# A hybrid decoder layer on eight cores: VectorE's order in the SSD stage, the S5 stage's layout and order, and six unread matmuls a chunk

## The edit

1. SSD, VectorE: the scaling of the N pieces and the making of the next group's convolution diagonals move behind the step's gating and `hT` update; the copy of the sample halo becomes a function of its own, in the old place.
2. SSD, TensorE: two pieces instead of one stand in front of the sample state's products, and six 512-column products go into the bank that the same chunk's late products overwrite. Nothing reads them.
3. S5's preparation: the weights winu and wglu are loaded during SSD's last tile; ScalarE's table functions stand among its drains of u instead of behind them.
4. S5's GLU: tiles follow positions (512 contiguous columns of x) instead of pairs of offsets within 8; the norm of FFN2 is done tile by tile in this loop, two tiles behind; FFN2's first gate and up weights are loaded behind the last S5 group. The arena is laid out anew for this.

```diff
@@ norm_square
+        if w == 2:
+            act.wait_ge(sem("s5x"), 8 * tt + c + 1)
@@ ffn_load_pool
-        for kc in (0, 4):
...
+        if 4 * f + gi != 4:
+            ffn_load_first(f, gi)
@@ ffn_pe
-                    if gi == 0 and fc == 0 and tt == 0:
-                        pe.wait_ge(sem("nstd"), 10 * f + 5)
+                    if gi == 0 and fc == 0 and tt == 0 and f == 0:
+                        pe.wait_ge(sem("nstd"), 5)
+                    if gi == 0 and fc == 0 and tt == 0 and f:
+                        pe.wait_ge(sem("gsig"), 20)
@@ ssd_pool
+                if k == 4 and g == 3 and c == 0:
+                    s5_weights_pool()
@@ ssd_pe
-                for p in pc[:1]:
+                for p in pc[:2]:
                     ssd_piece(p)
                 b = K - 17 * g - 2
                 if b >= 0:
+                    ssd_filler_pe(K)
                     ssd_sample_state_pe(g, b)
-                for p in pc[1:]:
+                for p in pc[2:]:
...
+    def ssd_filler_pe(K):
+        if K >= 2:
+            pe.wait_ge(sem("gated"), K - 1)
+        for i in range(6):
+            pe.matmul(ps[6 + K % 2][:, 0:512], ident_bf, h[:, i, 0:512], start=True, stop=True)
@@ ssd_dve
-                if k == 4 and c < 2 and g < 3:
-                    ssd_consts_dve(g + 1, c)
+                if k == 4 and c == 0 and g < 3:
+                    ssd_halo_dve(g + 1)
                 for p in pc:
-                    ssd_tail_dve(p)
+                    if p[0] != "N":
+                        ssd_tail_dve(p)
...
+                for p in pc:
+                    if p[0] == "N":
+                        ssd_tail_dve(p)
+                if k == 4 and c < 2 and g < 3:
+                    ssd_consts_dve(g + 1, c)
@@
+    def s5_weights_pool():
+        pool.wait_ge(sem("pj"), 100)
+        pool.wait_ge(sem("zj"), 60)
+        pool.dma_start(out=winu, in_=winu_d.rearrange("(kc p) f -> p kc f", p=128)).then_inc(sem("w_winu"), 16)
+        pool.dma_start(out=wglu, in_=wglu_d.rearrange("(kc p) f -> p kc f", p=128)).then_inc(sem("w_winu"), 16)
@@ s5_pre_act
+        s5_u_act(0)
         act.wait_ge(sem("c_s5"), 112)
         act.activation(out=s5id, in_=s5idf, func=AF.Copy).then_inc(sem("pact"), 1)
         act.activation(out=lam[:, 2, :], in_=lam[:, 2, :], func=AF.Exp).then_inc(sem("pact"), 1)
+        s5_u_act(1)
...
+        for i in range(6, 20):
+            s5_u_act(i)
@@ s5_pe
-        for k in range(6):
+        for k in range(7):
...
-                        rhs = vch[:, k4, 2 * k:2 * k + 2, 0:256] if k < 4 else vch[:, k4, 0:4, 256:272]
+                        rhs = vch[:, k4, :, 64 * k:64 * k + 64] if k < 4 else vch[:, k4, 0:4, 256:272]
...
+            if k >= 2:
+                norm_pe(2, k - 2)
@@ s5_dve
-                    dve.tensor_tensor(out=xv, in0=xv, in1=ps[2 + w % 4][:, :n].rearrange("p (a b) -> p a b", a=2 if k < 5 else 4), op=ALU.add).then_inc(sem("s5x"), 1)
+                    dve.tensor_tensor(out=x[:, dc, t0:t0 + n], in0=x[:, dc, t0:t0 + n], in1=ps[2 + w % 4][:, :n], op=ALU.add).then_inc(sem("s5x"), 1)
+            if k >= 2:
+                norm_dve(2, k - 2)
@@ s5_pool
+        pool.wait_ge(sem("ys5"), 32)
+        pool.wait_ge(sem("v_in"), 64)
+        ffn_load_first(1, 0)
@@ s5_act
+            if k >= 2:
+                norm_act(2, k - 2)
@@ tensor_program (scalar_program and vector_program likewise)
-        for tt in range(5):
-            norm_pe(2, tt)
         ffn_pe(1, 3)
```

More of the change, by code:

```diff
@@ L112, in get @@
             return ap
+    wg_s, wu_s, wd_s = [None, None], [None, None], [None, None]
     cv = Carver()
-    wg_s = [cv.get([128, 8, GMAX * 128], BF16) for i in range(2)]
-    wu_s = [cv.get([128, 8, GMAX * 128], BF16) for i in range(2)]
-    wd_s = [cv.get([128, GMAX, D], BF16) for i in range(2)]
+    wg_s[1] = cv.get([128, 8, GMAX * 128], BF16)
+    sg = [cv.get([128, 512], F32) for i in range(2)]
+    cv = Carver(20480)
+    wg_s[0] = cv.get([128, 8, GMAX * 128], BF16)
+    wu_s[0] = cv.get([128, 8, GMAX * 128], BF16)
     sq = cv.get([128, 8, 512], BF16)
+    wu_s[1] = cv.get([128, 8, GMAX * 128], BF16)
+    for i in range(2):
+        wd_s[i] = cv.get([128, GMAX, D], BF16)
+    cv = Carver(94208)
     rstd = [cv.get([128, 512], F32) for i in range(2)]
-    sg = [cv.get([128, 512], F32) for i in range(2)]
     actb = [cv.get([128, GMAX, 512], BF16) for i in range(2)]
@@ L137, in build @@
     cds = cv.get([128, 384], F32)
+    off_wssd = cv.off
     wssd = [cv.get([128, 8, 128], BF16) for _ in range(8)]
@@ L186, in build @@
     cv = Carver()
[L187 to L190, removed]
     s5v = cv.get([128, 36], F32)
     st0 = cv.get([128, 2, 16, 16], F32)
-    Bblk = cv.get([128, 16, 2, 128], BF16)
-    Cblk = cv.get([128, 32, 2, 128], BF16)
-    Tz = cv.get([128, 32, 128], BF16)
     mag = cv.get([128, 17, 16], F32)
@@ L201, in build @@
     s5id = cv.get([128, 128], BF16)
+    bsr = cv.get([128, 2, 2, 272], BF16)
+    bs = bsr.rearrange("p a b c -> p (a b c)").bitcast(F32)[:, 0:512].rearrange("p (a b c) -> p a b c", a=2, b=16)
+    hist = [bsr[:, k] for k in range(2)]
+    assert cv.off >= off_wssd and cv.off + 12288 <= off_wssd + 16384
+    wuo = cv.get([128, 4096], BF16)
+    winu = wuo.rearrange("p (a b) -> p a b", a=8)
+    wouts5 = wuo.rearrange("p (a b) -> p a b", a=4)
+    wglu = cv.get([128, 4, 512], BF16)
+    cv = Carver(20480)
+    Cblk = cv.get([128, 32, 2, 128], BF16)
+    Bblk = cv.get([128, 16, 2, 128], BF16)
+    Tz = cv.get([128, 32, 128], BF16)
     u_pm = cv.get([128, 4, 8, NB], BF16)
@@ L207, in build @@
     pw = cv.get([128, 17], F32)
-    bs = cv.get([128, 2, 16, 16], F32)
     cs_ = cv.get([128, 2, 16, 16], F32)
@@ L227, in build @@
     vch = u_pm[:, :, :, 0:272]
-    o5 = U.rearrange("p a b -> p (a b)")[:, 0:4 * 8 * 272].rearrange("p (a b c) -> p a b c", a=4, b=8)
+    o5 = U.rearrange("p a b -> p (a b)")[:, 0:4 * NT].rearrange("p (a b) -> p a b", a=4)
     cv = Carver(off_s5)
@@ L235, in build @@
     tD = cv.get([128, 2, 256], F32)
-    hist = [cv.get([128, 2, 272], BF16) for _ in range(2)]
     sgl = [t_.rearrange("p a b -> p (a b)") for t_ in tA]
@@ L251, in norm_bank @@
     def norm_bank(w):
-        return ps[7] if w in (1, 3) else ps[0]
+        return ps[0] if w == 0 else ps[7]
     def norm_square(w, tt, c):
@@ L315, in ffn_load_pool @@
         b = gi % 2
-        L = f * 4 + gi
-        Wg = wg_d[f].rearrange("(kc p) f -> p kc f", p=128)
-        Wu = wu_d[f].rearrange("(kc p) f -> p kc f", p=128)
         Wd = wd_d[f].rearrange("(fc p) d -> p fc d", p=128)
@@ L321, in ffn_load_pool, with ffn_load_first @@
             pool.wait_ge(sem("down"), 8 * (20 * f + 5 * (gi - 1)))
+        if 4 * f + gi != 4:
+            ffn_load_first(f, gi)
+        pool.dma_start(out=wd_s[b][:, :G, :], in_=Wd[:, c0:c0 + G, :]).then_inc(sem("wd%d" % b), 16)
+    def ffn_load_first(f, gi):
+        c0, G = GROUPS[gi]
+        b = gi % 2
+        Wg = wg_d[f].rearrange("(kc p) f -> p kc f", p=128)
+        Wu = wu_d[f].rearrange("(kc p) f -> p kc f", p=128)
         for kc in (0, 4):
@@ L324, in ffn_load_pool @@
             pool.dma_start(out=wu_s[b][:, kc:kc + 4, :G * 128], in_=Wu[:, kc:kc + 4, c0 * 128:(c0 + G) * 128]).then_inc(sem("wu%d_%d" % (b, kc)), 16)
-        pool.dma_start(out=wd_s[b][:, :G, :], in_=Wd[:, c0:c0 + G, :]).then_inc(sem("wd%d" % b), 16)
     def ffn_pool(f):
@@ L935, in ssd_pre_dve, with ssd_halo_dve, ssd_consts_dve @@
         dve.wait_ge(sem("pd_done"), 1)
-    def ssd_consts_dve(g, part):
+    def ssd_halo_dve(g):
         if g:
             dve.wait_ge(sem("cj"), 25 * g)
-        if part != 1:
-            dve.wait_ge(sem("c_conv0"), 16 * (g + 1))
-            dve.tensor_copy(out=xraw_s[:, :, :, 0:3], in_=conv0s.rearrange("p c (b k) -> p c b k", b=16)).then_inc(sem("xs0"), 1)
+        dve.wait_ge(sem("c_conv0"), 16 * (g + 1))
+        dve.tensor_copy(out=xraw_s[:, :, :, 0:3], in_=conv0s.rearrange("p c (b k) -> p c b k", b=16)).then_inc(sem("xs0"), 1)
+    def ssd_consts_dve(g, part):
         for cc in ((0, 1, 2), (3, 4), range(5))[part]:
@@ L981, in ssd_dve @@
         ssd_pre_dve()
+        ssd_halo_dve(0)
         ssd_consts_dve(0, 2)
@@ L1070, in s5_sp @@
         sp.wait_ge(sem("tz"), 128)
+    def s5_weights_pool():
[3 more added lines that the diff above has]
+        pool.dma_start(out=wglu, in_=wglu_d.rearrange("(kc p) f -> p kc f", p=128)).then_inc(sem("w_winu"), 16)
     def s5_load_pool():
         pool.memset(u_pm[:, :, :, 256:288], 0.0).then_inc(sem("pz"), 1)
-        pool.dma_start(out=winu, in_=winu_d.rearrange("(kc p) f -> p kc f", p=128)).then_inc(sem("w_winu"), 16)
-        pool.dma_start(out=wglu, in_=wglu_d.rearrange("(kc p) f -> p kc f", p=128)).then_inc(sem("w_winu"), 16)
         pool.memset(Cblk, 0.0)
@@ L1113, in s5_u_pe, with s5_u_act @@
             mm.then_inc(sem("kps"), 1)
[L1115 to L1127, removed]
+    def s5_u_act(i):
+        tt, kt = divmod(i, 4)
+        if i == 0:
```

(61 more changed lines are left out.)

## What the kernel has to compute

```python
x = x + 0.5 * swiglu(rmsnorm(x, ffn1_norm), ...)
h = rmsnorm(x, mix_norm)
proj = h @ w_in                       # split into u (S5), z, xBC, dt (SSD)
# S5: 32 groups x 16 channels, each a 64-dim complex diagonal state, scanned over positions
v  = gelu(s5_scan(u, ...))
o5 = v * sigmoid(v @ s5_w_glu + s5_b_glu)
# SSD: causal conv of width 4, chunked scan (chunks of 128), D skip, silu(z) gate, grouped RMSNorm
o_ssd = rmsnorm_grouped(ssd_chunked(silu(conv(xbc)), ...) * silu(z)) * ssd_norm
x = x + concat(o5, o_ssd) @ w_out
x = x + 0.5 * swiglu(rmsnorm(x, ffn2_norm), ...)
y = rmsnorm(x, final_norm)            # and the new S5, SSD and conv states
```

## The kernel as it stood

| what | value |
|---|---|
| time before, median of 3 runs | 2262.19 us (2244.76 to 2395.64) |
| the profiled execution's own time | 2261.26 us |
| its span (slowest of 8 cores) | 2259.4 us |
| PE busy | 1774.1 us, 79% |
| DVE busy | 1086.1 us, 48% |
| ACT busy | 712.0 us, 32% |
| POOL busy | 491.4 us, 22% |
| chain that ended last | PE 65%, DVE 10%, DMA 7%, ACT 7%, issue 6% |

### One profiled run, no edit

The page is one execution under the profiler, slowest core; times in us unless marked ns, Lnnn a source line. Parts: engine busy times, 40 slices in busy tenths (PEclk is TensorE's granted clock), DMA queues, the critical chain, the costliest instruction groups (busy, mean ns, idle before and its releaser), DMA issues.

```text
span 2259.4 us, 33549 instructions; the slowest of 8 cores (2216.6 to 2259.4 us)
## 1 busy us (share of the span) xinstructions
PE 1774.1 (79%) x10654; PEld 833.0 (37%) x10654; DVE 1086.1 (48%) x1964; ACT 712.0 (32%) x1512; POOL 491.4 (22%) x543
## 2 busy tenths in 40 slices
PE   2999999998567776777887777522457999999997
PEld 0344444444323332333343333211222444444443
DVE  1433233336235555565655657268977333323346
ACT  3211111125246443545464554120225111111134
POOL 1000000000035433554554455301621000000000
PEclk9999999999779787988898988765567999999999
DMA  9604113000465643655553462216124505020003
GB/s 225 96 1 63 23 12 46 1 1 1 63 82 78 98 52 66 87 96 75 78 101 62 79 90 55 55 42 72 40 45 73 95 1 85 1 46 11 1 13 142
DMA packets 107067, 132.78 MB, mean 59 GB/s; under 512 B 15468, under 2 KB 88940, under 8 KB 105836
## 3 DMA queue, kind: packets, MB, share of 16 engines
q0 software_dynamic: 31104, 48.81, 14.2%
q10 hardware_dynamic: 26656, 24.97, 10.9%
q1 hardware_dynamic: 49140, 56.86, 9.5%
HBM read 151.22 MB, written 27.61 MB: 79 GB/s over the span
## 4 chain that ended last, share of the span: by engine, by line
PE 65%; DVE 10%; DMA 7%; ACT 7%; issue 6%; POOL 2%; SPq 1%; POOLq 1%; DVEq 0%; ACTq 0%
PE ps L351 14%; PE ps L375 14%; PE ps L358 14%; PE ps L663 6%; PE ps L687 4%; PE ps L672 4%; ACT arena L804 2%; DMA arena<-a_scr 2%; PE ps L290 2%; DMA x<-xT 2%; DMA arena<-w_out_ssd 1%; PE ps L1088 1%; PE ps L1307 1%; DMA ssdp<-arena 1%; PE ps L752 1%
## 5 line engine op out<-in xcount | busy, mean ns | idle before, releaser
L406 DVE TENSOR_TENSOR arena<-ps,arena 128x512 bf16<-128x512 f32 (+1 forms) x220 | 131.5, 598 | 485.6 <-PE ps L358 462.4
L351 PE MATMUL ps<-h,arena 128*128 128x512 bf16 (+1 forms) x1760 | 356.2, 346 | 5.3 <-ACT arena L387 3.1
L387 ACT ACTIVATE arena<-ps 128x512 f32<-128x512 f32 (+1 forms) x220 | 114.9, 523 | 756.4 <-PE ps L351 755.4
L358 PE MATMUL ps<-h,arena 128*128 128x512 bf16 (+1 forms) x1760 | 350.6, 342 | 0.5 <-DVE arena L406 0.5
L375 PE MATMUL ps<-arena 128*128 128x512 bf16 (+1 forms) x1760 | 329.9, 342 | 8.0 <-ACT arena L272 3.6
L663 PE MATMUL ps<-h,arena 128*128 128x512 bf16 (+1 forms) x1280 | 263.9, 363 | 48.7 <-ACT arena L836 22.8
L414 DVE SCALAR_TENSOR_TENSOR x<-ps,x 128x512 f32<-128x512 f32 (+1 forms) x320 | 189.0, 598 | 144.6 <-PE ps L375 143.7
L375 PEld LDWEIGHTS ps<-arena 128*128 128x128 bf16 x1760 | 152.1, 98 | 180.5 <-issue 21.5
L351 PEld LDWEIGHTS ps<-h,arena 128*128 128x128 bf16 x1760 | 152.4, 99 | 176.0 <-issue 12.6
L358 PEld LDWEIGHTS ps<-h,arena 128*128 128x128 bf16 x1760 | 151.4, 98 | 168.3 <-issue 3.2
L663 PEld LDWEIGHTS ps<-h,arena 128*128 128x128 bf16 x1280 | 112.0, 104 | 171.9 <-issue 74.3
(11 more groups left out here) (243 smaller groups left out, 2102.6 us busy)
## 6 DMA issues: line engine op xcount, KB each, us to landing
arena<-a_scr ACTq DMA_DIRECT2D x31, 768.0 KB, 15.1
arena<-ssd SPq DMA_DIRECT2D x64, 192.0 KB, 3.1
ssds<-arena SPq DMA_DIRECT2D x64, 192.0 KB, 2.5
arena<-ffn_wg POOLq DMA_DIRECT2D x12, 768.0 KB, 23.2
arena<-ffn_wu POOLq DMA_DIRECT2D x12, 768.0 KB, 31.1
arena<-ffn_wd POOLq DMA_DIRECT2D x6, 1536.0 KB, 42.1
x<-xT SPq DMA_DIRECT2D x8, 1056.0 KB, 23.0
arena<-w_ssd POOLq DMA_DIRECT2D x32, 256.0 KB, 9.5
```

The source lines that it names most:

```text
L351: mm = pe.matmul(pg[:, :w], wg_s[b][:, kc, fc * 128:(fc + 1) * 128], h[:, kc, t0:t0 + w], start=(kc == 0), stop=(kc == 7))
L358: mm = pe.matmul(pu[:, :w], wu_s[b][:, kc, fc * 128:(fc + 1) * 128], h[:, kc, t0:t0 + w], start=(kc == 0), stop=(kc == 7))
L387: act.activation(out=sg[n % 2][:, :w], in_=ps[n % 2][:, :w], func=AF.Silu).then_inc(sem("sgd"), 1)
L406: dve.tensor_tensor(out=actb[T % 2][:, fc, :w], in0=ps[2 + n % 2][:, :w], in1=sg[n % 2][:, :w], op=ALU.mult).then_inc(sem("prod"), 1)
```

## A guess before measuring

SSD was taken as bound by the chain between TensorE and VectorE, S5's preparation as plainly serial. The terms -40 + 7 - 25 + 8 = -50 us gave 2212 us from 2262.19 us, range 2155 to 2275.

## On the chip

New time over old: 0.9967, so close to no change.

With the change the kernel takes 2242.52 us in the median against 2250.6 us before; the ratio is 0.9967, with a 95% interval of 0.9951 to 0.9982. That is a gain of 0.3%, where the forecast of 2212 us meant 1.7% (against 2250.6 us) to 2.2% (against the 2262.19 us it started from).

A forecast was written before the change was run, and what follows sets the result against it.

The forecast's parts named there:

- S5's preparation: Serial chain before S5's loop: early weights and table functions among the drains take both off the path, about -40 us.
- GLU and norm: S5's GLU loop with the mid norm merged in: serial rounds make the stretch 95 us where it was 88, +7 us.
- VectorE's order: In SSD, N work and diagonals leave the way of the O drains, for which TensorE waited 41.5 us: about -25 us.
- the six products: In SSD, 80 us over 60 chunks, partly in TensorE's idle time; a faster clock returns some 40 us: net +8 us.
- The way to 2310 us: Products stay on SSD's path, clock not lifted, +80 us; GLU rounds at low clock, +25 us; slower by over 2%: 0.12.

## Afterwards

### Why the prediction was wrong

The forecast was 2212 us, a gain of 50 us: -40 us for S5's preparation, +7 us for GLU and norm, -25 us for VectorE's order in SSD and +8 us for the six products. Measured were 2242.52 us against 2250.6 us, a gain of 8 us. The main cause of the small gain: VectorE's new order in SSD, forecast as a gain, is a loss, and SSD gave back most of what S5 brought. With S5's part alone and SSD as before, the kernel runs at 0.9835 of the time before; with the SSD part as well at 0.9967, so SSD's part costs 1.3%, about 30 us. Of S5's gain the stages show 30.6 us; why SSD was 10 us shorter in the trace with S5's part alone than in the trace of the kernel before (776.1 against 786.2 us) stays open.

**S5's preparation, forecast -40 us: right.** It fell from 138.9 to 100.2 us, -38.7 us. The chain had shown it as serial: 13.61 us for weights, 29.37 us for the projection, and then the tables. After the change the tables start 8 us behind SSD's last drain.

**GLU and norm, forecast +7 us: right.** The stretch grew from 81.7 to 89.3 us. Folding a norm of 32 us into a loop does not remove it when squares, norm sum and output products wait for one another in each round: in the merged stretch of 96 us TensorE was busy 61.3 us and waited 11.1 us for the squares alone.

**VectorE's order, forecast -25 us: the step that failed.** It said that the N scaling and the diagonals would leave the way of the O drains (VectorE's adding of finished output products to x), for which TensorE had waited 41.5 us. Little of that work stood there: the N piece of a full tile belongs to the chunk before its O pieces, so behind the gating its scaling comes closer to the drains, not farther from them. Without the six products TensorE waited 54.4 us for the drains in the old order and 64.0 us in the new one, with the products 33.8 and 33.7 us (medians over the cores); what shortened the wait, from 41.5 to 34.1 us on the slowest cores, were the products, which stand among the O pieces. Taken alone, without the six products, the new order lengthened SSD from 776.0 to 801.8 us; with them, from 794.0 to 804.0 us. The error was to look at the drains alone and not at what the N scaling itself releases: the O pieces of the next chunk read its result. In the old order it ran as soon as ScalarE's root was there, the O piece followed at its end, and the gating paid for it. Behind the gating and the `hT` update the scaling ends later, and the O pieces and the next chunk's operands with it. From gating to gating, in the middle tiles, the chunk with the N piece became 1.93 us shorter (15.03 to 13.10 us) and the next one 3.19 us longer (6.90 to 10.09 us). There the work was moved from one chunk to the next at a loss of 1.26 us each time, which makes 10 us over the eight middle tiles.

Of these 1.26 us, 0.81 us match the scaling's own longer duration, 2.89 us for three operations where it had been 2.08 us; it now runs beside GpSimd's copy of `hT` and the product behind it, which had both come after the scaling. The late N scaling alone made SSD 14 us longer and the ratio 0.9925 where neither part of the order gave 0.9841. The late diagonals bring 10 to 12 us more: SSD rose from 790.1 to 801.8 us, the mean over all cores and runs by 10 us (give or take 4), and the loss stands in the chunks where they are made.

**The six products, forecast +8 us (80 of cost, 40 given back by the clock, which leaves 32 for what idle time hides): direction right, and not independent of the order.** They took 93.3 us of TensorE, not 80, and the granted clock in SSD rose from 0.86 to 0.92. Without the new order they lengthened SSD by 18 us, with it by 2 us, which is why taking them out of the changed kernel moved the time by less than could be measured (0.9975 against 0.9967). The difference stands in few chunks. With the new order and no products the chunks behind the late diagonals were slow: six of them took 105.2 us, and 89.8 us with the products, where VectorE's work collided less with GpSimd's; in the old order the same chunks took 87.2 and 84.3 us. The collision is read from the traces, and no run tested it. Behind the sample's products instead of in front they cost 13 us more. The way to 2310 us that the prediction named, with the products' 80 us and 25 us for the norm in the loop, adds up to 2327 us from its own terms (2262 + 80 + 25 - 40); neither price came, as the products cost 2 to 18 us and the norm in the loop 7.6 us.

So the two parts of SSD act on one another, and a sum of two separate terms could not show it. Forecast as -25 and +8 us, which makes -17 us, they measured +28 us together against SSD without either, 804.0 against 776.0 us.

### What to carry to other kernels

Before work is moved behind a step that waits, ask which engine reads its result and when: a long wait in front of an operation says that the engine was free, not that its result was not urgent. Follow one unit and its successor together, from the same event to the same event; here the chunk that got shorter would have looked like a gain by itself. Two changes to the same stage should be timed in all four combinations: here the losses of 26 and 18 us made 28 us together, and only the four traces showed that the shorter wait belonged to the other change.

### What the runs showed of the hardware

An operation of VectorE can become slower by the place it is moved to. In the runs without products the three N operations, each reading two tensors of the on-chip memory in float32, took 2.08 us where GpSimd was idle, and 2.89 us where GpSimd's copy of `hT` began 0.2 us after them and its product with `hT` 1.0 us after that. GpSimd's rows, first in the old order, then with the late scaling:

```profile
1133.30 1.83 POOL L598 CAST arena<-arena 128x384 bf16<-128x384 f32 x1 [5.47 <-DVE arena L1076]
1135.28 0.83 POOL L601 TENSOR_TENSOR arena<-arena 128x384 f32<-128x384 f32 x1
1136.05 0.50 POOL L606 CAST arena<-arena 128x384 bf16<-128x384 f32 x1
```

```profile
1153.74 0.89 POOL L598 CAST arena<-arena 128x384 bf16<-128x384 f32 x1 [2.36 <-DVE arena L1077]
1154.78 1.09 POOL L601 TENSOR_TENSOR arena<-arena 128x384 f32<-128x384 f32 x1
```

The copy took 1.83 us beside VectorE's products of the next chunk, 0.89 us beside the N scaling, and a copy of the same shape (L606) 0.50 us beside the O drains, which read only one of their tensors from that memory. The scaling in turn lost 0.81 us: one by one its three operations took 0.75, 0.99 and 1.31 us, where each had taken 0.75 us (medians over the cores), so 0.25 us were lost beside the copy and 0.57 us beside the product. Spans on GpSimd are rough. The Trainium skill says, on the page "SBUF — State Buffer", section "SBUF: two separate sides", that VectorE and GpSimd share one pair of ports as an exclusive lock, taken for a whole instruction, and that a VectorE operation with two inputs in that memory takes part against a GpSimd operation that reads it. The 0.81 us that the scaling lost and the 1.83 us of the copy agree with that, each side losing time in turn; no run here tests the lock by itself. An operation can also become faster by its place: all convolution diagonals together took VectorE 38.2 us in the kernel before and 22.3 us in the changed one.

Products whose result nobody reads did lift the granted clock, from 0.86 to 0.92 over SSD on core 3, and to 0.93 with VectorE's old order; but in that order the kernel was slower with them than without (0.9895 against 0.9841 with intervals that overlap, SSD 794.0 against 776.0 us, the mean over all cores and runs 2209.7 against 2195.4 us). A higher clock is no gain by itself where it has to be bought with TensorE's time.
